# First norm and index projection in one stage, gate products between the steps of the indexer's scores, the sample's tile in two column groups

### What does this kernel compute?

```python
u = rmsnorm(x, ln1_g)                       # (1088, 1024)
z = u @ w_in                                # 3908 columns: qa, ka, va, qi, ki, wi, qr, kr, vr, gr
s = einsum("bthd,bsd->bths", qi, kidx) * IDX_DIM ** -0.5      # 4 index heads of 64
score = einsum("bths,bth->bts", relu(s), wi)                  # prompt: 1024 keys, sample: 2048 cached + own
_, idx = top_k(score, k_top)                                  # 256 keys, attended by qa, ka, va
ret = silu(gr) * group_norm(retention(qr, kr, vr))
h = x + concat([att, ret]) @ w_out
y = h + hmoe(rmsnorm(h, ln2_g))             # top 2 of 32 experts
```

### What does the change do?

The first norm and the index projection become one stage: TensorE transposes tile s, projects tile s-1 and transposes back the projected tile s-2. `y` is cleared in this stage, from a buffer that GpSimd fills, and the stage's clearing, tables and weights are waited for at its end. The gate product, the bias rows and all index scores become a second stage with one list of steps, which TensorE, ScalarE and VectorE each go through in the same order: between two steps of the scores stand one to three steps of the gate product. The gate's units are 384, 384 and 320 tokens wide (before 512, 512 and 64). Two index heads are scored as a pair, one per half of the array's rows. The sample's cached keys have four buffers (before two); the buffers in PSUM for keys and heads are single (before double). In every projection of the sample's 64 rows the weight's columns are halved, and the halves go to two groups of 64 array columns (`tile_position`). The bisection's last 14 steps and the choice of keys come two units later in the mixers.

```diff
@@ -56,6 +56,14 @@
     return slice(i * P, i * P + rows_of(i))
 
 
+def column_groups(i, n):
+    if i < NT:
+        return [(slice(0, P), slice(0, n))]
+    return [(slice(c * NS, (c + 1) * NS), slice(c * (n // 2), (c + 1) * (n // 2))) for c in range(2)]
...
-def norm_and_transpose(nc, name, tile_rows, g_dram, identity, uT, xn_dram=None, tables=(), casts=(), weights=()):
+def first_norm_and_index(nc, S, A, g_dram, identity_dram, w, w_dram, z, nat, rows_out, tables, casts, weights):
...
+                sp.dma_start(x[:rows_of(i), i % 3, :], S["x_rows"](i)).then_inc(x_loaded[i % 3], 16)
+                with nc.allow_non_contiguous_dma(reason="small tables"):
+                    if i == 0:
+                        sp.dma_start(A["identity"][:, :], identity_dram).then_inc(id_loaded, 16)
+                        sp.dma_start(g[:, :], g_dram.rearrange("o (k p) -> p (o k)", p=P)).then_inc(g_loaded, 16)
...
+            sp.wait_ge(blank_ready, 1)
+            for r in range(NE * CAP, SLOTS * CAP, P):
+                sp.dma_start(S["y"][r:r + P, :], blank[:, :]).then_inc(cleared, 16)
+            sp.wait_ge(cleared, 16 * (SLOTS - NE) * CAP // P)
+            sp.wait_ge(tables_loaded, 16 * len(tables))
...
+            act.dma_start(w, w_dram).then_inc(w_loaded, 16)
...
+            for s in range(TILES + 3):
+                if s < TILES:
+                    norm(s)
+                if 0 <= s - 2 < TILES:
+                    take(s - 2)
+                if 0 <= s - 3:
+                    take_turned(s - 3)
...
+            for s in range(TILES + 2):
+                if s < TILES:
+                    norm(s)
+                if 0 <= s - 1 < TILES:
+                    take_turned(s - 1)
+                if 0 <= s - 2:
+                    spread(s - 2)
...
+            def project(i):
+                if i == 0:
+                    pe.wait_ge(w_loaded, 16)
+                pe.wait_ge(taken, i + 1)
+                if i >= 2:
+                    pe.wait_ge(z_taken, i - 1)
+                for k in range(KD):
+                    for rows, of in column_groups(i, N_QI):
+                        mm = nc.tensor.matmul(psZ[i % 2][rows, :of.stop - of.start], A["uT"][:, k, cols_of(i)], w[:, k, of],
+                                              start=(k == 0), stop=(k == KD - 1), tile_position=(0, rows.start), skip_group_check=True)
+                mm.then_inc(z_ready, 1)
...
+            for s in range(TILES + 2):
+                if s < TILES:
+                    turn(s)
+                if 0 <= s - 1 < TILES:
+                    project(s - 1)
+                if 0 <= s - 2:
+                    turn_back(s - 2)
...
+            nc.gpsimd.memset(blank[:, :], 0.0).then_inc(blank_ready, 1)
...
-def gate(nc, S, A, w, w_loaded, blank, skewed):
...
-def index_projection(nc, A, w, w_loaded, z, nat, rows_out):
...
+def gate_and_scores(nc, S, A, X, w, w_gate_loaded, skewed):
+    FIRST = PAST + DS - SEQ
+    blocks = list(range(TOPK // P, NT))
+    chunks = [(i, k0, min(512, (i + 1) * P - k0)) for i in blocks for k0 in range(0, (i + 1) * P, 512)]
+    pairs = [(i, k0, n, h) for i, k0, n in chunks for h in range(0, IH, 2)]
+    gate_units = [(b, t) for b in range(PAIRS) for t in (0, 3, 6)]
+    width = lambda t: 3 * P if t < 6 else TOK - 6 * P
+    bias_parts = [(a, min(512, HOT - a)) for a in range(0, HOT, 512)]
+    key_parts = [(half, rr) for half in range(2) for rr in (0, 4)] + [None]
+    KP = len(key_parts)
+    R_BUFS, KX_BUFS = 4, 4
+    order = []
+    given = [0]
+    def gate_steps(n):
+        for g in range(given[0], min(given[0] + n, KD * len(gate_units))):
+            order.append(("gate", g))
+        given[0] = min(given[0] + n, KD * len(gate_units))
+    gate_steps(KD)
+    for q in range(len(bias_parts)):
+        order.append(("bias", q))
+        gate_steps(1)
+    for p in range(8):
+        order.append(("pair", p))
+        gate_steps(1)
+        order.append(("keys", p))
+        gate_steps(1)
+    for m in range(KP):
+        order.append(("heads", m))
+        gate_steps(1)
+        order.append(("pair", 8 + m))
+        gate_steps(1)
+        if m:
+            order.append(("sum", m - 1))
+    order.append(("sum", KP - 1))
+    for p in range(13, len(pairs)):
+        order.append(("pair", p))
+        gate_steps(2)
+        order.append(("keys", p - 5))
+        gate_steps(2)
+    order.append(("keys", 15))
+    gate_steps(3)
+    for m in range(KP, 2 * KP):
+        order.append(("heads", m))
+        gate_steps(3)
+        if m > KP:
+            order.append(("sum", m - 1))
+    gate_steps(KD * len(gate_units))
+    order.append(("sum", 2 * KP - 1))
...
+        psG = [ps(f"psG{j}", [P, 512]) for j in range(2)]
+        psS = [ps(f"psS{j}", [P, 512]) for j in range(2)]
+        psB, psK, psQ, psR = ps("psB", [H, 512]), ps("psK", [P, 4, P]), ps("psQ", [P, 512]), ps("psR", [NS, 512])
...
+            for c, col in enumerate((QR, KR)):
+                sp.dma_start(A["w"][:, c, :, :], S["w_in"][:, col:col + W].rearrange("(k p) n -> p k n", p=P)).then_inc(A["w_loaded"][c], 16)
+            for h in range(H):
+                sp.dma_start(S["skew"][h], S["bias_rows"][h:h + 1, FIRST:FIRST + SEQ + P].to_broadcast([P, SEQ + P])).then_inc(skewed, 16)
+                sp.dma_start(S["skew_s"][h * DS:(h + 1) * DS, :], S["bias_rows"][h:h + 1, :PAST + 2 * DS].to_broadcast([DS, PAST + 2 * DS])
+                             ).then_inc(skewed, 16)
...
+            def gate_step(g):
+                q, k = divmod(g, KD)
+                b, t = gate_units[q]
+                if g == 0:
+                    pe.wait_ge(w_gate_loaded, 16)
+                if k == 0 and q >= 2:
+                    pe.wait_ge(g_taken, q - 1)
+                mm = nc.tensor.matmul(psG[q % 2][:, :width(t)], w[:, k, b * P:(b + 1) * P], A["uT"][:, k, t * P:t * P + width(t)],
+                                      start=(k == 0), stop=(k == KD - 1))
+                if k == KD - 1:
+                    mm.then_inc(g_ready, 1)
...
+            def pair(p):
+                i, k0, n, h0 = pairs[p]
+                if p:
+                    pe.wait_ge(s_taken, 2 * p)
+                for hh in range(2):
+                    half = slice(hh * 64, hh * 64 + 64)
+                    mm = nc.tensor.matmul(psS[hh][:, :n], A["qiT"][half, h0 // 2, cols_of(i)], A["kiT"][half, k0:k0 + n], start=True, stop=True)
+                mm.then_inc(s_ready, 1)
+            def keys(q):
+                b, j = divmod(q, 2)
+                pe.wait_ge(kx_loaded[b % KX_BUFS], 16 * (b // KX_BUFS + 1))
+                if q:
+                    pe.wait_ge(kxT_ready, q)
+                for rr in range(4):
+                    e0 = (4 * j + rr) * 2
+                    mm = nc.tensor.transpose(psK[:, rr, :], kx[:, b % KX_BUFS, e0:e0 + 2, :].rearrange("p r e -> p (r e)"), A["identity"][:, :])
+                mm.then_inc(kx_turned, 1)
...
@@ -355,8 +585,8 @@
     turn_no = {t: n for n, t in enumerate(t for some in turns_in for t in some)}
     turned_by = lambda kind, q: turn_no[kind, q] + 1
     halving_in = {3 * p + 2: (2 * p, 2 * p + 1) for p in range(TILES)}
-    halving_in.update({SECOND + n - 2 * TILES: (n,) for n in range(2 * TILES, BISECT)})
-    CHOOSE = SECOND + BISECT - 2 * TILES
+    halving_in.update({SECOND + 2 + n - 2 * TILES: (n,) for n in range(2 * TILES, BISECT)})
+    CHOOSE = SECOND + 2 + BISECT - 2 * TILES
     blocks = list(range(TOPK // P, NT))
 
     with ExitStack() as ctx:
@@ -453,8 +683,9 @@
                 if u >= 2:
                     pe.wait_ge(z_taken, u - 1)
                 for k in range(KD):
-                    mm = nc.tensor.matmul(psZ[u % 2][:rows_of(i), :], A["uT"][:, k, cols_of(i)], w[:, c, k, :],
-                                          start=(k == 0), stop=(k == KD - 1))
+                    for rows, of in column_groups(i, W):
+                        mm = nc.tensor.matmul(psZ[u % 2][rows, :of.stop - of.start], A["uT"][:, k, cols_of(i)], w[:, c, k, of],
+                                              start=(k == 0), stop=(k == KD - 1), tile_position=(0, rows.start), skip_group_check=True)
                 mm.then_inc(z_ready, 1)
 
             def turn(kind, q):
@@ -580,11 +811,15 @@
                         dst = vr(p)[:n, :]
                     else:
                         dst = A["va"][:n, i, :]
-                    nc.scalar.activation(dst, psZ[u % 2][:n, :], ACT.Copy).then_inc(z_taken, 1)
+                    for rows, of in column_groups(i, W):
+                        ins = nc.scalar.activation(dst[:, of], psZ[u % 2][rows, :of.stop - of.start], ACT.Copy)
+                    ins.then_inc(z_taken, 1)
                 elif p < TILES:
                     if p:
...
-def index_scores(nc, S, A, X):
...
@@ -1565,6 +1634,13 @@
 
         @block.tensor
         def _(pe):
+            def project_sample():
+                for k in range(KD):
+                    for rows, of in column_groups(NT, D):
```

(125 more changed lines are left out.)

433 lines of the change are left out of this document (197 added, 236 removed).

### What did one profiled run look like?

One profiled execution on the slowest core, in us unless ns is written; L12 is line 12 of the kernel. 1 busy time (PEld: TensorE's weight loads), 2 busy tenths in 40 slices (PEclk: granted clock), 3 DMA queues, 4 the chain that ended last, 5 costly groups with the idle time before them and its releaser, 6 DMA issues. The chain is left out here.

```text
span 1622.0 us, 23056 instructions
## 1 busy us (share of the span) xinstructions
PE 1401.2 (86%) x8715; PEld 706.9 (44%) x8715; DVE 753.4 (46%) x1908; ACT 495.2 (31%) x932; POOL 164.8 (10%) x210
## 2 busy tenths in 40 slices
PE   3999887999999999989995999889990599999970
PEld 3446422545454444436653676535540233333320
DVE  5001823687868977847775666412225111111115
ACT  3101522445455775226663333200000011111110
POOL 0001100000000000000003333000003200100005
PEclk7899858999999999999997999999995799999995
DMA  7470513000104000030004999768320499999978
GB/s 210 101 281 7 174 37 78 1 1 1 26 1 156 23 13 26 27 130 1 1 2 121 418 418 417 303 250 302 126 72 1 134 389 422 423 421 422 423 285 330
DMA packets 88025, 282.76 MB, mean 174 GB/s; under 512 B 35768, under 2 KB 37464, under 8 KB 67288
## 3 DMA queue, kind: packets, MB, share of 16 engines
q1 hardware_dynamic: 63312, 162.00, 27.4%
q0 software_dynamic: 21168, 107.01, 17.1%
q10 hardware_dynamic: 3456, 12.58, 1.9%
HBM read 240.03 MB, written 46.65 MB: 177 GB/s over the span
## 5 line engine op out<-in xcount | busy, mean ns | idle before, releaser
L456 PE MATMUL x_psZ<-w,uT 128*128 128x512 f32 (+1 forms) x864 | 385.0, 601 | 6.3 <-PEq L65 6.3
L456 PEld LDWEIGHTS x_psZ<-w,uT 128*128 128x128 f32 (+1 forms) x864 | 157.5, 187 | 204.7 <-issue 203.7
L1959 PE MATMUL e_psG<-e_wgu,e_xT 128*32 128x512 f32 x1536 | 171.6, 599 | 7.2 <-DMA e_wgu<-in_w_up 5.6
L1573 PE MATMUL o_ps<-o_w,k_mixT 128*128 128x512 f32 (+1 forms) x288 | 128.9, 601 | 6.8 <-DMA o_w<-in_w_out 6.8
L2024 DVE TENSOR_TENSOR e_h<-e_gate,e_psG 128x256 f32<-128x256 f32 x24 | 14.7, 612 | 248.5 <-ACT e_gate L1991 248.5
L1076 DVE TENSOR_SCALAR_CACHE_REDUCE x_junk<-sc,x_mid 128x384 bf16<-128x384 f32 (+3 forms) x128 | 109.2, 909 | 1.1
L1959 PEld LDWEIGHTS e_psG<-e_wgu,e_xT 128*32 128x32 f32 x1536 | 48.8, 111 | 112.9 <-issue 112.9
L1944 PE MATMUL e_psY<-e_wd,e_hT 128*32 128x512 f32 x768 | 87.4, 595 | 1.8 <-ACT e_hT L1997 1.8
L1573 PEld LDWEIGHTS o_ps<-o_w,k_mixT 128*128 128x128 f32 (+1 forms) x288 | 52.3, 187 | 71.3 <-issue 62.2
L1332 PE MATMUL s_psK<-k_identity,s_ring 128*128 128x128 f32 x512 | 65.7, 284 | 16.2 <-DMA s_ring<-in_cache_k,k_quarter_id 16.0
L1059 ACT ACTIVATE mask_s<-sc_s,x_nmid 64x2112 bf16<-64x2112 f32 x32 | 65.7, 2052 | 22.0 <-DVE x_nmid L1072 21.9
(11 more groups left out here) (324 smaller groups left out, 1977.0 us busy)
## 6 DMA issues: line engine op xcount, KB each, us to landing
e_wgu<-in_w_gate SPq DMA_DIRECT2D x32, 1024.0 KB, 13.0
e_wgu<-in_w_up SPq DMA_DIRECT2D x32, 1024.0 KB, 15.2
e_wd<-in_w_down SPq DMA_DIRECT2D x32, 1024.0 KB, 13.0
w<-in_w_in SPq DMA_DIRECT2D x6, 2048.0 KB, 9.6
y_rows<-e_y ACTq DMA_DIRECT2D x24, 512.0 KB, 8.0
y_rows<-sc SPq DMA_DIRECT2D x18, 512.0 KB
skew<-bias_rows SPq DMA_DIRECT2D x8, 576.0 KB
n_x<-in_x_prompt SPq DMA_DIRECT2D x8, 512.0 KB, 4.4
```

Source lines behind the costliest of these rows:

```text
L456: mm = nc.tensor.matmul(psZ[u % 2][:rows_of(i), :], A["uT"][:, k, cols_of(i)], w[:, c, k, :], start=(k == 0), stop=(k == KD - 1))
L1573: mm = nc.tensor.matmul(ps[:n, i % 2, half * 512:(half + 1) * 512], A["mix"](i)[:, k, :], w[:, k, half * 512:(half + 1) * 512], start=(k = ...
L1959: mm = nc.tensor.matmul(psG[strip(s), v, :].rearrange("p (c f) -> p c f", c=2), xT[:, v, k, strip(s)], wgu[:, slot_of(v, s), :, k, :], sta ...
```

### What were the times without the change?

| what | before |
|---|---|
| time, median of 3 runs (range) | 1625.03 us (1623.83 to 1631.98) |
| profiled execution: its own time, span of the trace | 1623.91 us, 1622.0 us |
| busy: TensorE, VectorE, ScalarE | 1401.2, 753.4, 495.2 us |
| first product of the gate stage, on the trace's clock | 40.38 us |
| first product of the index projection | 115.28 us |
| first product of the index scores | 163.61 us |
| first product of the mixers | 255.59 us |
| first product of the output projection, last of its sample's tile | 1061.49 us, 1214.09 us |
| TensorE busy in 600 to 680 us (mixers) | 80.00 us of 80 |

### What was predicted before the run?

Ahead of the mixers, short stages with barriers were taken to leave TensorE unfilled; the mixers were taken as TensorE-bound. Savings of 55 + 13 + 6 - 1 = 73 us gave 1552 us, range 1532 to 1582 us.

### Did it help?

New time over old: 0.9516, so faster.

| what | before | after |
|---|---|---|
| time, median (range) | 1624.94 us (1623.83 to 1631.98) | 1547.53 us (1545.45 to 1550.25) |
| ratio after / before, 95% interval | | 0.9516 [0.9494, 0.9538] |
| profiled execution: time, span of the trace | 1623.91, 1622.0 us | 1550.25, 1548.2 us |
| first product of the gate | 40.38 us | 69.79 us |
| first product of the mixers | 255.59 us | 191.29 us |

The kernel is 77.4 us faster. In the two traces, from stage start to stage start: everything ahead of the mixers 255.59 to 191.29 us (64.3 us less), the mixers 468.10 to 455.05 us (13.05 less), both attentions 337.80 to 344.47 us (6.7 more), the output projection 154.5 to 148.8 us (5.7 less), the rest 2.6 us more: 73.8 us, the difference of the spans.

What follows compares the result with a forecast made beforehand.

Steps and rivals of the forecast that it cites:

- 55 us gained ahead of the mixers: Stages before the mixers: the mixers start near 196 us instead of 255.6 us, 59 us off, of which 55 were counted.
- 13 us in them by the column groups: Mixers: six sample units fall from 7.1 us or more to about 3.6 us, 21 us in all, 13 us counted.
- 6 us in the output projection: Output projection: the sample's two halves of 7.08 us become one, saving 6 us.
- 1 us lost by moving the bisection's last steps two units later: Mixers: the later bisection costs 1 us at the stage's end.
- The low clock, named as the way to a slower kernel: Gate and scores: waits between interleaved steps keep TensorE slow, 104 us become 208 us, kernel 1654 us; slower given 0.02.
- The first stage: Norm and index projection: nine tiles from about 13 us to 72 us, the next stage starting near 79 us.
- The clearing of `y`, counted as ending together with the tiles: First stage: clearing y (9.4 MB) ends at about the same time as the nine tiles, about 72 us.
- The second stage: Gate, bias and scores: 104 us at full clock, 6 us of stalls, 7 us for last reductions and barrier.
- The term that was too small: Gate products on TensorE in the stage ahead of the mixers: worth about 61 us.
- The pairs: Index scores ahead of the mixers: scores paired by heads take at most 15 us, as their widths give.
- keys, heads, sums and bias: Stage ahead of the mixers: cache keys, heads and sums about 24 us, bias 4 us.
- the third weight: Mixers: it must land in time; with little slack on VectorE and ScalarE, a reason to count 13 of 21 us.

### Why was the prediction right?

It forecast 1552 us: 55 us gained ahead of the mixers, 13 us in them by the column groups, 6 us in the output projection, and 1 us lost by moving the bisection's last steps two units later. The kernel takes 1547.53 us. In the two traces these stages gave 64.3, 13.05 and 5.7 us, while stages that the change leaves alone took 9 us more, most of it scatter. So the traces differ by 73.8 us and the medians by 77.4 us. That the forecast sum of 73 us comes so near to the traces' 73.8 us is luck: too little ahead of the mixers and the scatter behind them cancel.

**Main cause: the order of the steps on TensorE ahead of the mixers.** The gate product and the scores took 166.88 us as two stages and take 121.50 us as one, 45.4 of the 77.4 us. With the same stage, buffers and paired heads, but the whole gate product first and the scores in their old order, the stage took 191.59 us and the kernel 1615.07 us, against 1547.53 us as changed and 1624.94 us before. With the gate first and the sample's and the prompt's scores mixed, the stage took 138.54 us. So inside the merged stage the order gave 70 us, 53 us by the mixing and 17 us by the gate products between: 34 us of it in TensorE's busy time (147.39 against 113.53 us for the same products), that is the clock, and 36 us in waits. But 25 us of the 70 us only make good what merging in the old order cost. There each pair of heads filled both buffers that the prompt's scores have in PSUM and waited about 1 us for ScalarE to empty them; before the change there were three, with one head in each. That these buffers are the reason is argued from the waits: no run kept the old number in the merged stage, so what the order gives with it is not shown.

**The low clock, named as the way to a slower kernel, is real.** The prediction let it double 104 us of products and put the kernel at 1654 us (its own terms give 1552 + 104 = 1656 us). With the gate first and the scores in their old order TensorE was granted 0.50 for 109 us, while none of its waits there was longer than 1.2 us; what came before it fell was a row of pairs with waits of about 1 us between them. With the sample's steps between the same pairs it stayed at 1.00 for 45 us. The Trainium skill (TensorE: Matmul & The Clock Gate, Part 1) says that the gate passes half or all of the pulses by how busy the engine has been; the trace agrees, with a pair at 1.13 us and at 2.08 us.

**The sizes that were off.** *The first stage* (norm and index projection) was to let the next one start near 79 us; it started at 69.79 us. Nine tiles were given the 59 us from 13 to 72 us, though the forecast's own 6.03 us a tile make 54 us; a tile took 5.56 us, and the last transposition ended at 62.1 us. The stage gained 18.9 us, 12.0 us of it by overlap: with all tiles normalised before the first is projected, the next stage starts at 81.75 us. Of the other 7 us, 3.9 us are the barrier that is gone between norm and projection, and 3.6 us are shorter projections (the sample's in column groups, the first ones at a higher clock), less 0.5 us at the end. The clearing of `y`, counted as ending together with the tiles, lasted to about 68.3 us and kept the stage open some 4 us longer: the wait at its end was 7.65 us, and 3.80 us where TensorE finished later. *The second stage* (gate and scores) was to take 117 us and took 121.5 us: 113.5 us busy, where 104 us had been counted, and 8.0 us waits and end, where 13 us had. The term that was too small is the gate: 61 us counted, 61.5 us measured where it runs in one block, 67.4 us between the steps of the scores. The pairs took 18.2 us and not at most 15 us; keys, heads, sums and bias came out as counted.

**The column groups** were given 21 us in the mixers, cut to 13 us for want of slack on VectorE and ScalarE and for the third weight, and 6 us in the output projection. A unit (one projection of the sample's tile) went from 7.08 to 3.67 us, and the mixers lost 13.05 us: 9.2 us in the sample's tile of the first round (30.39 to 21.19 us), where no wait for the third weight shows, and 5.3 us in that of the second (27.06 to 21.76 us), less 1.5 us elsewhere. With one group again the mixers took 470.99 instead of 455.05 us and the output projection 154.4 instead of 148.8 us. The Trainium skill (TensorEngine Tiling (Array Packing), Theoretical Speedup) gives up to 2 times for a dimension of at most 64; the trace agrees, with 1.93 times. The same page of the Trainium skill (PSUM Bottleneck) warns that tiling does not speed up the emptying of PSUM. Here the copies alone were not what held TensorE: in its wait of 3.40 us behind the second unit ScalarE first finished a bisection step and then emptied a unit.

**The step that failed: the bisection's move was counted as a cost of 1 us.** It is what lets the second round's groups gain. With the bisection's last steps back at their old units the sample's tile of that round took 27.35 us, no less than the 27.06 us before the change, and TensorE waited 2.97 us there for VectorE, which worked 22.55 us of it; with the move the tile took 21.76 us. Behind that tile the move cost 0.25 us (187.23 against 186.98 us). The kernel's time without the move was 1553.41 us, by the ratios some 4.5 us more (0.9544 against 0.9516): of the size of the tile's 5.6 us, but inside the scatter, so the move's worth rests on the traces. That the 13 us came out right is luck: the cut for missing slack and the gain of the move, which made slack, set each other off.

What stays open: what the merged stage would take with the old number of buffers in PSUM, and what the paired heads and the four key buffers are worth by themselves.

### What carries over to other kernels?

Where a chain of short products waits for its buffers in PSUM to be emptied, put products that wait for nothing between its steps, and count the gain twice, in the waits that are filled and in the clock of all the products around them; then take off what the filler loses by being cut up (here 6 of 61 us). Merge stages for the sake of the order that becomes possible: merged with fewer buffers and in the old order, they were slower here than the separate ones. Before making a tile's products shorter, see which other engine works beside that tile, and move its work to where the products are still long.

### What did the runs show of the hardware?

With the gate first and the scores in their old order, the clock fell to half in a stretch whose waits were about 1 us each, and stayed at 0.50 for 109 us, nearly to the end of the scores. The same pairs with the sample's steps between them, and waits of mostly 0.4 to 0.6 us, were granted 1.00 for 45 us. Two column groups of 64 gave 1.93 times the rate: a unit took 3.67 us in products of 256 columns, and 7.08 us in one group with products of 512.
